# First mixer: the low parts of six weight units are made on the pool engine

**Profiler page.** The page is one execution under the profiler, slowest core; times in us unless marked ns, Lnnn a source line. Parts: engine busy times, 40 slices in busy tenths (PEclk is TensorE's granted clock), DMA queues, the critical chain, the costliest instruction groups (busy, mean ns, idle before and its releaser), DMA issues.

```text
span 924.2 us, 16723 instructions
## 1 busy us (share of the span) xinstructions
PE 913.8 (99%) x6111; PEld 810.2 (88%) x6111; DVE 680.7 (74%) x1252; ACT 550.9 (60%) x977; POOL 76.6 (8%) x104
## 2 busy tenths in 40 slices
PE   9999999999999999999999999999999999999997
PEld 8999888888888987888888888999899889999985
DVE  4978678767667788588776686999576767678875
ACT  5654465545455678566554545866577645467783
POOL 0000010111110000100000000000000005532200
PEclk9999999999999999999999999999999999999999
DMA  8665557665655332676655554343245555423312
GB/s 314 221 206 178 190 177 237 223 211 199 219 199 182 114 116 85 207 279 204 206 184 201 184 178 162 139 142 133 69 137 206 179 185 189 142 96 111 116 37 87
DMA packets 43757, 158.11 MB, mean 171 GB/s; under 512 B 5456, under 2 KB 6240, under 8 KB 42928
## 3 DMA queue, kind: packets, MB, share of 16 engines
q1 hardware_dynamic: 41520, 147.79, 47.1%
q0 software_dynamic: 1888, 8.77, 2.7%
q10 hardware_dynamic: 288, 0.72, 0.3%
HBM read 155.82 MB, written 1.05 MB: 170 GB/s over the span
## 4 chain that ended last, share of the span: by engine, by line
PE 91%; DVE 4%; ACT 3%; DMA 1%; issue 1%; SPq 0%; DVEq 0%; ACTq 0%
PE ps L773 16%; PE ps L558 8%; PE ps L559 8%; PE ps L560 8%; PE ps L771 8%; PE ps L613 8%; PE ps L615 8%; PE ps L617 8%; PE ps L768 2%; PE ps L1148 2%; DMA raw<-stream_dram 1%; PE ps L1097 1%; PE ps L1123 1%; PE ps L769 1%; DVE wl L1795 1%; PE ps L596 1%
## 5 line engine op out<-in xcount | busy, mean ns | idle before, releaser
L1795 DVE TENSOR_TENSOR wl<-raw,wh 128x1024 fp32r<-128x1024 f32 x270 | 332.7, 1238 | 100.6 <-ACT wh L1402 50.3
L1234 ACT ACTIVATE wh<-raw 128x1024 fp32r<-128x1024 f32 x174 | 182.1, 1058 | 100.8 <-DMA raw<-stream_dram 89.7
L773 PE MATMUL ps<-hxa,wh 128*128 128x512 f32 x616 | 219.5, 396 | 0.0
L558 PE MATMUL ps<-hxa,wh 128*128 128x256 f32 x672 | 196.4, 292 | 1.1 <-DVE wl L1795 0.5
L559 PE MATMUL ps<-hxa,wh 128*128 128x256 f32 x672 | 189.9, 283 | 0.0
L560 PE MATMUL ps<-hxa,wl 128*128 128x256 f32 x672 | 189.8, 282 | 0.0
L771 PE MATMUL ps<-hxa,wl 128*128 128x256 f32 x616 | 171.9, 279 | 0.0
L1402 ACT ACTIVATE wh<-raw 128x1024 fp32r<-128x1024 f32 x96 | 101.6, 1058 | 59.0 <-PE ps L617 20.7
L773 PEld LDWEIGHTS ps<-hxa,wh 128*128 128x128 f32 x616 | 115.6, 188 | 23.9
L558 PEld LDWEIGHTS ps<-hxa,wh 128*128 128x128 f32 x672 | 128.3, 191 | 8.1 <-issue 5.2
L559 PEld LDWEIGHTS ps<-hxa,wh 128*128 128x128 f32 x672 | 128.5, 191 | 0.2
(11 more groups left out here) (372 smaller groups left out, 1306.5 us busy)
## 6 DMA issues: line engine op xcount, KB each, us to landing
raw<-stream_dram SPq DMA_DIRECT2D x271, 512.0 KB, 3.7
biasm<-bias_dram POOLq DMA_DIRECT2D x12, 192.0 KB, 4.1
w<-w_dram POOLq DMA_DIRECT2D x1, 2048.0 KB, 8.9
mlw<-mlw_dram POOLq DMA_DIRECT2D x1, 1056.0 KB, 6.6
x<-x_dram SPq DMA_DIRECT2D x1, 1024.0 KB, 7.9
mem<-memT_dram SPq DMA_DIRECT2D x1, 1024.0 KB, 8.5
memx<-mem_dram SPq DMA_DIRECT2D x1, 1024.0 KB, 5.8
grow<-rows_dram POOLq DMA_DIRECT2D x2, 512.0 KB, 3.8
```

Of the source, the lines that this page charges most:

```text
L558: pe.matmul(o, wh[:, w_s, w_cols], act[hi], start=start, stop=False, skip_group_check=True)
L773: return pe.matmul(o, wh[:, s % RING, wc], hx[:, k, :, :], start=False, stop=(k == KC - 1), skip_group_check=True)
L1234: act.activation(wh[:, v % RING, :], raw[:, v % RAW, :], ACT.Copy).then_inc(wh_ready, 1)
L1795: dve.tensor_tensor(wl[:, s % RING, :], raw[:, s % RAW, :], wh[:, s % RING, :].bitcast(F32), ALU.subtract).then_inc(wl_ready, 1)
```

**Starting point.**

- time, median of three runs: 929.76 us (925.64 to 931.46)
- profiled execution: its own time: 925.97 us
- profiled execution: span of the instructions: 924.2 us
- TensorE busy: 913.8 us (99%)
- VectorE busy: 680.7 us (74%)
- ScalarE busy: 550.9 us (60%)
- POOL busy: 76.6 us (8%)
- granted TensorE clock: 0.998 of full speed
- loaded by DMA: 158 MB, 171 GB/s over the span

**Computes.**

```python
proj = h @ a_w_in[i]                       # 1024 -> u, b_gate, c_gate (768 each), q_mem (256)
y_tok = _short_conv(u, b_gate, c_gate, a_conv_w[i])   # three taps over c_gate * u, times b_gate
mem_kv = mem_n @ w_mem_kv[i]               # keys and values of the memory attention
y_mem = _mem_attention(q_mem, mk, mv)
x = x + jnp.concatenate([y_tok, y_mem], axis=-1) @ w_out
```

**Change tried.** Units 7, 9, 11, 13, 15 and 17 get their low part on POOL in place of DVE. POOL does them first of all, ahead of its DMAs. For unit u it waits for the high part (`wh_ready` at u + 1) and for the low part of unit u - 1 (`wl_ready` at u). DVE's `ahead` skips these units, and ahead of the low part of the next, even unit it waits until POOL's is there, so the counter `wl_ready` still goes up in the order of the units. What is computed is the same.

```diff
+POOL_LOW = (7, 9, 11, 13, 15, 17)
...
             def ahead(u):
-                if u + AHEAD < UNITS:
-                    low(u + AHEAD, u + AHEAD + 1)
+
+                s = u + AHEAD
+                if s >= UNITS or s in POOL_LOW:
+                    return
+                if s - 1 in POOL_LOW:
+                    dve.wait_ge(wl_ready, s)
+                low(s, s + 1)
...
         @block.gpsimd
         def _(pool):
+            for u in POOL_LOW:
+                pool.wait_ge(wh_ready, u + 1)
+                pool.wait_ge(wl_ready, u)
+                nc.gpsimd.tensor_tensor(wl[:, u % RING, :], raw[:, u % RAW, :], wh[:, u % RING, :].bitcast(F32),
+                                        ALU.subtract).then_inc(wl_ready, 1)
+
             pool.wait_ge(unit_done, PF0["gu", 0, 0])
```

**Forecast.** TensorE, busy 99% of the span, bounds the kernel, with 0.90 us to win. Instead +2.33 us at the diagonals and another +0.8 at the memory keys make +3.1: 929.76 + 3.1 = 932.9 us, range 927.5 to 937.0.

**After the run.** New time over old: 1.0045, so close to no change.

The changed kernel takes 931.66 us (median of 18 runs, 929.12 to 934.51), the kernel before 927.92 us (median of 18, 925.41 to 931.46). The ratio is 1.0045, 95% interval 1.0033 to 1.0056: slower by 3 to 5 us, clear of the measurement's noise and far inside 1%. The forecast was 3.1 us slower, 932.9 us; the median of before came down by 1.8 us with more runs.

What follows compares the result with a forecast made beforehand.

Steps and rivals of the forecast that it cites:

- POOL's price: Cost of one 1024-column subtraction on POOL: 2.40 us taken, 2.88 us kept as the end of the forecast's case.
- the two plain rows: Undisturbed POOL instructions in the trace before, 0.72 us for 256 columns and 1.00 us for 384, extended to 2.40 us.
- Rival (c): POOL subtractions in the first mixer cost 6 us each and TensorE waits for them: 948.5 us, chance 0.05.
- the far row: POOL instruction of 0.806 us for 120 columns in half the partitions, 6.7 ns a column: up to 6.9 us a subtraction.
- The collision: First mixer: DVE instructions reading two SBUF tiles wait for POOL's end, then take their own length less 0.14 us.
- Rival (b): No collision of POOL and DVE: DVE is early at both joints, the 0.90 us is won, 928.9 us; chance 0.08.
- Rival (d): The delays fall into unseen slack and the shift does nothing: within 1 us of before, 929.8 us; chance 0.10.
- Rival (a): DVE keeps the port through its run, POOL delivers unit 9 late, TensorE waits 1.6 to 1.7 us: 931.4 us; chance 0.15.
- Joint 1: TensorE's wait for the diagonals at 40.22 us, behind the first convolution: forecast to move to 42.55, +2.33 us.
- Joint 2: TensorE's wait for the memory keys at 47.00 us, behind the second convolution: 3.12 us late, another +0.8 us.
- the walk: Step-by-step timing of POOL, DVE, ACT and TensorE through the first mixer, ending 3.1 us later.
- They end about 5 us later than before and still ahead of their readers: Third group's takings, queued on DVE behind unit 18's subtraction: about 5 us later, yet in time for their readers.

**Why the prediction was right, point by point.**

- **POOL's price:** 2.40 us from the two plain rows; measured 2.35 to 2.41. Rival (c), the far row's 6 us, fell with it, and so did the estimate of 3.2 us from the cycle figures of the Trainium skill, GPSIMD Engine Reference, section 3.1. The measured ratio of 1.96 that the Trainium skill gives in the same section holds here (2.40 / 1.22 = 1.97).
- **The collision:** held instructions as named, `hxm` and both `cu`, over by 1.56, 1.74 and 2.20 us. Rival (b) is out: unused subtractions slow the kernel, memsets of the same length hardly do. Rival (d) is out by the joints. Rival (a) did not occur in the changed kernel, where no POOL subtraction was longer than 2.41 us; one of the unused ones was (3.43 us).
- **Joint 1:** +2.33 forecast, +2.17 and +2.42 in the two profiles. **Joint 2:** +3.12 forecast, +2.87 and +3.12. Both a little small in the first since its convolution began 0.1 to 0.2 us earlier than in the walk.
- **"They end about 5 us later than before and still ahead of their readers":** this step was incomplete, and whether it was wrong stays open. I followed the takings of the third group directly behind unit 18, and not the load of unit 20, its split and the convolution behind it. That chain was 1.8 us late with unit 17 alone, with a wait of 0.4 us for `mv`; but a load of unit 21 that landed late gave the same wait where unit 17 had stayed on DVE. Behind unit 12 the changed kernel has +0.44 and +0.05 us in its two profiles, the kernel before +0.29 against itself.
- **Not foreseen:** that behind a wait of 2 to 3 us the clock may stand at half for 3 us, as in three of the six profiles with such a wait, at a cost of up to 1.4 us. The timed 4.2 us (1.0045 of 927.92) lie about 1 us over the 3.2 to 3.3 us of the two profiles by the end of the first mixer. The estimate of 1.2 us from the clocks of the timed executions is large enough for that; the wait for `blocks` may have a part in it, which is not shown.
- **The number:** part of its closeness is luck. The median of 929.76 us that it started from was 1.8 us too high, and the cost of 3.1 us was too low (3.7 us by the medians, 4.2 by the ratio), so 932.9 came within 1.3 us of 931.66. The prediction also took 1% as the least that a measurement can tell; with 18 runs the interval is 0.12% to each side, and the change is clear of it.
- The profile's 6.3 us are 0.88 at the start, 2.87 and 0.44 in the first mixer, and 2.0 at `blocks`. A single pair of profiles would have put almost half of it down to the change wrongly.

**What to carry to other kernels.**

Work moved to POOL is not beside DVE if both read two tiles in SBUF: here each early POOL subtraction held the next DVE instruction with two SBUF inputs, or the step behind it, for the rest of its 2.4 us. So count its length against DVE's order, not against POOL's idle time. An engine that is 74% busy may still be the one that a chain hangs on; before taking load off it, look at what its few waited-for results stand behind. Where the bottleneck engine is 99% busy, all that a shift can win is its idle time in that stage, here 0.90 us, and that bound is read before anything else.

**What the runs showed of the hardware.**

- POOL's subtraction of two 128 x 1024 float32 tiles takes 2.40 us, DVE's 1.22 us.
- A POOL subtraction in flight held DVE instructions with two SBUF inputs (a pair of 0.87 us took 2.43, `cu` of 0.43 took 2.17 and 2.63), and with unit 9 alone a `tensor_scalar` from SBUF to SBUF (0.35 to 2.37 us). It left `t_c`, which reads PSUM, at 0.42 us.
- A POOL memset in flight leaves a DVE instruction with two SBUF inputs at 0.43 us, and holds a `tensor_scalar` from SBUF to SBUF (0.35 us) until the memset ends: 0.74 and 1.14 us.
- After TensorE had been busy 0.33 of 3 us, the granted clock stood at 0.50 for 2 to 3 us, and one unit took 4.45 us in place of 3.1. After waits of 2.9 and 3.2 us at the same place in two executions of the changed kernel, and of 3.1 us with units 7, 9 and 11 on POOL, it did not fall.
- 32 POOL additions of 64 x 120 beside a busy DVE took from 24.1 to 26.8 us between executions, as 10 or 12 of them were held, and a wait of TensorE of 0 to 2.0 us hangs on that.
